# Reordering the start of a two-block transformer kernel: modulation copies and tiles of x first, the context's norm after them, one low part on GpSimd

## The diff under test

ScalarE makes modulation copy 3 directly behind copy 2 and ahead of `high(0)`; `high(1)` and the square root of the context's norm come behind the tiles of x. VectorE makes the constants, `low(0)` and the tiles of x ahead of the context's norm. `low(1)` goes from VectorE to GpSimd.

```diff
@@ gpsimd
+            pool.wait_ge(raw_hi, 2)
+            pool.wait_ge(raw_split, 1)
+            pool.tensor_tensor(lows[:, 1, :], raw_of(1), highs[:, 1, :].bitcast(F32), ALU.subtract).then_inc(raw_split, 1)
@@ vector
             for t in range(KT):
                 dve.tensor_tensor(k.xT[:, t, :], k.xT[:, t, :], rx, ALU.mult).then_inc(scaled, 1)
+            dve.wait_ge(mod_done, 4)
+            b16 = col(k, "b_mod", 0, 16).unsqueeze(2).to_broadcast([P, 16, 2])
+            link(dve.tensor_tensor(m1[:], ps[:, 7, 0:32].rearrange("p (j s) -> p j s", s=2), b16, ALU.add))
+            g8 = col(k, "norm1").unsqueeze(2).to_broadcast([P, 8, 2])
+            dve.scalar_tensor_tensor(a1[:], m1[:, 8:16, :], 1.0, g8, ALU.add, ALU.mult).then_inc(affine, 1)
+            dve.wait_ge(affine, 1)
...
+            low(0)
+            h_lows(k.xT, h_high, h_low, 0, 0)
             dve.wait_ge(summed, 2)
             dve.tensor_scalar(rc, ps[:, 6, 0:C], 1.0 / D, EPS, ALU.mult, ALU.add).then_inc(root_in, 1)
             dve.wait_ge(root_out, 2)
             link(dve.reciprocal(rc, rc))
             for t in range(KT):
                 dve.tensor_tensor(ctxT[:, t, :], ctxT[:, t, :], rc, ALU.mult).then_inc(scaled, 1)
-
-            dve.wait_ge(mod_done, 4)
...
-            low(0)
-            h_lows(k.xT, h_high, h_low, 0, 0)
-            low(1)
+            dve.wait_ge(raw_split, 2)
             h_lows(ctxT, hc_high, hc_low, 1, KT)
             low(2)
@@ scalar
             act.activation(rx, rx, ACT.Sqrt).then_inc(root_out, 1)
-            act.wait_ge(root_in, 2)
-            act.activation(rc, rc, ACT.Sqrt).then_inc(root_out, 1)
...
             mod_copy(2)
+            mod_copy(3)
             high(0)
-            high(1)
-            mod_copy(3)
             act.wait_ge(affine, 1)
             for s, (y, h) in enumerate(((k.xT, h_high), (ctxT, hc_high))):
+                if s:
+                    high(1)
+                    act.wait_ge(root_in, 2)
+                    act.activation(rc, rc, ACT.Sqrt).then_inc(root_out, 1)
                 for t in range(KT):
```

More of the change, by code:

```diff
@@ L321, in _ @@
                 dve.tensor_tensor(k.xT[:, t, :], k.xT[:, t, :], rx, ALU.mult).then_inc(scaled, 1)
[L322 to L327, removed]
             dve.wait_ge(mod_done, 4)
@@ L349, in _ @@
             h_lows(k.xT, h_high, h_low, 0, 0)
-            low(1)
+            dve.wait_ge(summed, 2)
+            dve.tensor_scalar(rc, ps[:, 6, 0:C], 1.0 / D, EPS, ALU.mult, ALU.add).then_inc(root_in, 1)
+            dve.wait_ge(root_out, 2)
+            link(dve.reciprocal(rc, rc))
+            for t in range(KT):
+                dve.tensor_tensor(ctxT[:, t, :], ctxT[:, t, :], rc, ALU.mult).then_inc(scaled, 1)
+            dve.wait_ge(raw_split, 2)
             h_lows(ctxT, hc_high, hc_low, 1, KT)
```

## The computation

```python
mod_x = (jax.nn.silu(c) @ w_mod[l] + b_mod[l])[:, None, :]      # w_mod: (1024, 6*1024)
mod_c = jax.nn.silu(c_ctx) @ w_mod[l] + b_mod[l]
sh1, sc1, gt1, sh2, sc2, gt2 = jnp.split(mod_x, N_MOD, axis=-1)
csh1, csc1, ... = jnp.split(mod_c, N_MOD, axis=-1)
px = jnp.split(modulate(rms_norm(x, norm1[l]), sh1, sc1) @ w_in[l], splits, axis=-1)      # x: 512 x 1024
pc = jnp.split(modulate(rms_norm(ctx, norm1[l]), csh1, csc1) @ w_in[l], splits, axis=-1)  # ctx: 256 x 1024
...                                                             # attention, recurrence, experts, second block
```

## The kernel as it stood

| quantity | before |
|---|---|
| median of 3 runs | 2444.51 us |
| profiled execution, its own time | 2442.62 us |
| its span in the profile | 2440.7 us |
| TensorE matmul busy | 2242.6 us (92%) |
| VectorE busy | 1774.9 us (73%) |
| ScalarE busy | 917.0 us (38%) |
| GpSimd busy | 623.6 us (26%) |

### Profiler output for the unedited kernel

One profiled execution on the slowest core, in us unless ns is written; L12 is line 12 of the kernel. 1 busy time (PEld: TensorE's weight loads), 2 busy tenths in 40 slices (PEclk: granted clock), 3 DMA queues, 4 the chain that ended last, 5 costly groups with the idle time before them and its releaser, 6 DMA issues. The chain is left out here.

```text
span 2440.7 us, 32296 instructions
## 1 busy us (share of the span) xinstructions
PE 2242.6 (92%) x12803; PEld 1994.2 (82%) x12803; DVE 1774.9 (73%) x2977; ACT 917.0 (38%) x1202; POOL 623.6 (26%) x352
## 2 busy tenths in 40 slices
PE   5999887968998999899999899999999897799997
PEld 3888676756888999899999899999999675576775
DVE  7545677764589999999996687887786655756543
ACT  4222233333232233465653233333333433466432
POOL 0000132310445777522333433333331000000000
PEclk8999999989999999999999999999999999899999
DMA  6567300011236777788899999999997122111221
GB/s 251 204 236 247 140 18 1 1 47 74 87 117 204 233 249 244 257 315 323 323 349 360 363 353 361 351 354 354 351 354 253 63 86 79 51 61 61 78 87 69
DMA packets 178103, 488.73 MB, mean 200 GB/s; under 512 B 13696, under 2 KB 80384, under 8 KB 166432
## 3 DMA queue, kind: packets, MB, share of 16 engines
q1 hardware_dynamic: 141088, 352.43, 41.9%
q0 software_dynamic: 36864, 134.23, 14.2%
HBM read 432.08 MB, written 52.43 MB: 199 GB/s over the span
## 5 line engine op out<-in xcount | busy, mean ns | idle before, releaser
L1066 PE MATMUL ps<-h_high,u_high 128*128 128x384 f32 (+1 forms) x1216 | 430.9, 354 | 41.8 <-POOL u_low L1256 19.1
L1068 PE MATMUL ps<-h_high,u_low 128*128 128x384 f32 (+1 forms) x1216 | 421.8, 347 | 0.0
L1067 PE MATMUL ps<-h_low,u_high 128*128 128x384 f32 (+1 forms) x1216 | 421.6, 347 | 0.0
L1066 PE MATMUL ps<-w_high,v_high 128*128 128x384 f32 x1024 | 344.2, 336 | 10.2 <-DVE w_low L1636 10.2
L1067 PE MATMUL ps<-w_low,v_high 128*128 128x384 f32 x1024 | 343.5, 335 | 0.0
L1068 PE MATMUL ps<-w_high,v_low 128*128 128x384 f32 x1024 | 343.4, 335 | 0.0
L1066 PEld LDWEIGHTS ps<-h_high,u_high 128*128 128x128 f32 x1216 | 231.3, 190 | 57.2 <-POOL u_low L1256 22.1
L1066 PE MATMUL ps<-h_high,w_high 128*128 128x512 f32 x560 | 228.6, 408 | 27.5 <-DVE h_low L2280 10.3
L1393 ACT ACTIVATE v_high<-v_raw 128x2048 fp32r<-128x2048 f32 x64 | 122.6, 1916 | 346.3 <-PE ps L1068 346.3
L1067 PEld LDWEIGHTS ps<-h_low,u_high 128*128 128x128 f32 x1216 | 231.6, 190 | 8.2 <-issue 1.2
L1068 PEld LDWEIGHTS ps<-h_high,u_low 128*128 128x128 f32 x1216 | 231.1, 190 | 8.0
(11 more groups left out here) (415 smaller groups left out, 4353.6 us busy)
## 6 DMA issues: line engine op xcount, KB each, us to landing
v_raw<-in_peer_v SPq DMA_DIRECT2D x64, 1024.0 KB
w_raw<-in_w SPq DMA_DIRECT2D x99, 512.0 KB, 3.7
u_first<-in_uT SPq DMA_DIRECT2D x32, 1024.0 KB
u_second<-in_uT SPq DMA_DIRECT2D x32, 1024.0 KB
xT<-in_late_w SPq DMA_DIRECT2D x56, 512.0 KB, 4.3
gelu_up<-gelu SPq DMA_DIRECT2D x128, 192.0 KB
gates<-gates_sb SPq DMA_DIRECT2D x12, 2048.0 KB
weighted<-gelu_up SPq DMA_DIRECT2D x64, 384.0 KB
```

What stands on the lines that cost most here:

```text
L1066: pe.matmul(out, wh, mh, start=start, stop=False)
L1067: pe.matmul(out, wh, ml, start=False, stop=False)
L1068: return pe.matmul(out, wl, mh, start=False, stop=stop)
```

## Expected

It took a serial chain into TensorE, through VectorE's list, as the bound. Terms -3.5 - 1.2 + 5.5 = +0.8 us, with about 2.5 us of half clock more likely than not; forecast 2446.8 us, range 2444.3 to 2449.2.

## Timing with the edit

About level: a run takes 0.22% more time than it did.

The changed kernel is slower: 2449.2 us median of 20 runs, against 2444.05 us for the kernel before, measured beside it. The ratio of the two, taken without two slow runs of the kernel before (3217 and 5671 us), is 1.0022, 95% interval 1.0015 to 1.0029, so about 5.4 us are lost. The profiled execution took 2448.49 us, its span 2446.6 us.

What follows compares the result with a forecast made beforehand.

Steps and rivals of the forecast that it cites:

- the place: TensorE's wait for the third weight piece's low part: grows to about 6.0 us, and a shift there is carried on.
- the clock: TensorE after the longer wait: some 5 us at half speed, a loss of about 2.5 us, more likely than not.
- the shift of piece 2: Third piece's low part on VectorE: -3.5 for the earlier start, -1.2 low pass, +5.5 context's norm, sum +0.8 us.
- the slow tail: Slower by over 0.2%, chance 0.12: clock falls for longer and GpSimd's pass slows VectorE's list, some 5.5 us in all.
- the likeliest time: Whole kernel: predicted 2446.8 us, with chance 0.83 of staying within 0.2%.
- slow case: Strongest way to over 0.2% slower: longer clock fall plus GpSimd's pass slowing VectorE's list, 2450 us; chance 0.12 for all slower.

## Review

### Why the prediction was off

**The main cause.** The change moved VectorE's norm of the context (5.45 us) out of a stretch where VectorE waited for TensorE anyway, into its list ahead of the low part of weight piece 2 (the third of the projection's 32 pieces), which TensorE waits for. TensorE began the projection 3.95 us earlier, then waited 6.14 us instead of 1.68 ahead of piece 2, which started 2.93 us later than before, and then ran half of it at half clock for another 2.50 us. Together these are 5.43 us in the traces, and the measured ratio of 1.0022 is about 5.4 us. With the norm put back and all else of the change kept, the kernel took 2444.85 us against 2443.66, ratio 1.0006 (0.9996 to 1.0015), and 0.65 us of the 5.43 are left in the trace. With the norm late but piece 2 split ahead of the context's tiles, it took 2444.73 us, ratio 1.0005 (0.9995 to 1.0015), and 0.13 us are left.

**Right: the place.** The prediction said that the first two pieces start early for nothing, that the low part of piece 2 decides, that the wait there grows to about 6.0 us, and that what is lost there is carried on. The wait measured 6.14 us, but that its size fits is luck. The sum was 1.7 + 3.5 for the earlier start + 0.8 for the later low part. TensorE ended piece 1 only 1.53 us earlier (60.39 against 61.92), since a late tile of x and half clock held it up on the way, and piece 2's low part came 2.93 us later: 1.68 + 1.53 + 2.93 = 6.14.

**Right: the clock.** It put the loss from half clock at about 2.5 us. With TensorE kept at work by 24 added matmuls in the wait, piece 2 ran at clock 1.00 and lost 0.04 us instead of 2.50 in the trace; that kernel took 2447.98 us, ratio 1.0014 (1.0004 to 1.0023), which is not clear of the changed kernel's 1.0022. The Trainium skill, page "TensorE: Matmul & The Clock Gate", Part 1, says that the throttled state is the default and activity releases it. The traces agree: behind the 6.14 us wait the granted clock was 0.50 from 66.5 to 71.8 us, and 1.00 again from 76 us. That the size fits to the digit is in part luck: behind a wait of 7.18 us, in the kernel with the low part of piece 1 back on VectorE, half clock cost 1.36 us.

**Wrong: the shift of piece 2, forecast as +0.8 us, measured as +2.93.** The sum was -3.5 for the constants, -1.2 for the low pass of piece 1 that leaves VectorE and +5.5 for the norm. These terms came out as -3.95, -1.13 and +5.45. Two were missing:

- **GpSimd's pass was taken as free** ("GpSimd has time for it") and its effect on VectorE was left to the slow tail. This is the step that failed. The pass costs 2.06 us: the VectorE operation that met it took 2.60 us instead of 0.54, and ended 0.29 us behind it. With the pass back on VectorE (2446.44 us, ratio 1.0010), all eight such operations took 0.54 us. So the move took 1.13 us off VectorE's list and put 2.06 us on it.
- **VectorE stood idle for 0.51 us** between the norm and the context's lows. Its cause stays open. The change puts a wait for GpSimd's count there, but the pass had ended at 49.71 us, and two of the other kernels, with the norm put back and with piece 2 ahead of the context's tiles, keep this wait and show no such gap.

-3.95 - 1.13 + 5.45 + 2.06 + 0.51 = 2.94 us, where 2.93 were measured. With 2.50 for the clock the sum is 5.4 us.

The price of GpSimd's pass could have been read in the trace of the kernel before, in the timeline at 712 us:

```profile
712.78 4.62 POOL L1256 TENSOR_TENSOR u_low<-u_first,u_high 128x2048 fp32r<-128x2048 f32 x1 [5.47 <-ACT u_high L1387]
...
713.44 3.99 DVE L1553 TENSOR_SCALAR peer_half<-peer_pos 128x32 uint32<-128x32 uint32 x1
```

A VectorE operation on 32 elements a partition took 3.99 us, where the shortest of the same line took 0.18, and it ended when GpSimd's pass did (713.44 + 3.99 = 717.43 against 712.78 + 4.62 = 717.40). The Trainium skill, page "SBUF — State Buffer", section "Who interferes with whom", says that the two engines share a pair of ports as an exclusive lock, that a tensor_scalar can take it in a two-port mode, and that the second to start blocks until the first is done. The traces agree in the times: 2.60 or 2.61 us in the four profiles with GpSimd's pass, 0.54 without. That the ports are the reason no run here shows.

**Wrong: the likeliest time.** The prediction named both 0.8 and 2.5 us, but forecast only 2.3 more than the 2444.51 us before, discounting the clock, which did fall. With the two missing terms its own sum would have been 0.8 + 2.06 + 0.51 + 2.5 = 5.9 us, or 2450.4 us, above its range's end of 2449.2. Its slow case of about 2450 us, with 0.12 for all that is slower by over 0.2%, had GpSimd's effect in it, but beside it a clock that falls for longer; the clock cost 2.50 us, as the sum had it.

**Open.** Past 260 us the shift wanders. In the changed kernel it falls from 5.4 to 3.4 us between 260 and 400 us, where the granted clock from 258 to 330 us was 0.95 against 0.91 in the kernel before; it falls on to 2.8 us near 1030 us and is 5.9 at the end. In the kernel with the wait filled it goes from 1.15 to -0.8 and then to 3.6. None of this follows from the change by any row read here, so that 5.43 us by 70 us and 5.4 us in the measured times agree so closely is in part chance. The timed intervals, about 0.1% to either side, do not settle it. The price of GpSimd's pass is shown as a duration in the traces; in the measured times it is not clear of the noise (1.0010, 1.0001 to 1.0018, without it, 1.0022, 1.0015 to 1.0029, with it).

### What to carry to other kernels

Before moving work out of an engine's wait to let a consumer start earlier, find the next thing the consumer will wait for and put the moved work behind that: an early start ahead of a later wait only makes the wait longer, and a longer wait can cost clock as well. When a pass is handed to GpSimd, look in the trace for VectorE operations that ran beside GpSimd's, and charge VectorE's list with the stall and not only with the saving (here 2.06 against 1.13 us). A gain on one engine (here the turned modulation, ready at 40.14 instead of 43.82 us in the kernel with the norm put back) is worth next to nothing while another engine's list holds the same point until 43.6: the constants came 0.26 us earlier.

### What the hardware showed beyond that

The clock of the first 40 us differs from one profile to the next of nearly the same work: the constants that wait for the turned modulation came at 38.08, 39.20, 39.90 and 42.29 us in four kernels whose work up to there is the same, with a granted clock from 34 to 39 us of 1.00, 0.72, 0.66 and 0.50 in this order. The old order hid this, since the norm held the constants until 43.6 us. Nor does the length of a wait by itself decide in these traces whether half clock follows: the 1.68 us wait of the kernel before was followed by full clock. In the kernel with the norm put back, a wait of 1.62 us, with one of 0.22 us soon behind it, was followed by half clock:

```profile
54.47 0.50 PE L1069 MATMUL ps<-h_high,w_high 128*128 128x512 f32 x1 [1.62 <-DVE h_low L343]
...
55.66 0.79 PE L1069 MATMUL ps<-h_high,w_high 128*128 128x512 f32 x1 [0.22 <-DVE h_low L343]
56.25 0.63 PE L1070 MATMUL ps<-h_low,w_high 128*128 128x512 f32 x1
```

In the changed kernel so was a wait of 1.86 us, for a tile of x under GpSimd's stall:

```profile
50.78 0.50 PE L1069 MATMUL ps<-h_high,w_high 128*128 128x512 f32 x1 [1.86 <-DVE h_low L337]
51.12 0.41 PE L1070 MATMUL ps<-h_low,w_high 128*128 128x512 f32 x1
51.35 0.60 PE L1071 MATMUL ps<-h_high,w_low 128*128 128x512 f32 x1
...
52.55 0.63 PE L1070 MATMUL ps<-h_low,w_high 128*128 128x512 f32 x1
```
